# Attention: value products in two 64-column halves, key sums on GpSimd, a head's preparation spread over its steps

### Which function is being tuned?

```python
def block(bi):                                   # 128 queries at a time
    s = jnp.einsum('bhqd,bhkd->bhqk', qb, k).astype(jnp.float32) * scale
    s = s + (dq[..., :, None] - d_cum[:, :, None, :])
    s = jnp.where(mask, s, NEG_INF)
    p = jax.nn.softmax(s, axis=-1)
    return jnp.einsum('bhqk,bhkd->bhqd', p.astype(v.dtype), v)
...
y = jnp.concatenate([y_r, y_a], axis=-1) @ w_out[l]
res = DEEPNORM_ALPHA * x.astype(jnp.float32) + gate[:, None, :].astype(jnp.float32) * y.astype(jnp.float32)
```

### What does the change do?

The even key tile's product goes to partitions 0 to 63 of `psO` and the odd one's to partitions 64 to 127, each with 64 columns of weights; the ones column is gone. The softmax sums come from GpSimd, which adds the tiles of exponentials elementwise into `total`. At a chunk's end TensorE turns both `ot` (now 128 rows) and `total`, VectorE adds the two halves, sums the 128 partial sums of each query, and divides. There are four `pt` tiles. The splits of the next head are spread over steps 0 to 10, its first pass over steps 2 to 16 with two or three chunks to a step. All DMAs are issued by SyncE. The weights' gate is no longer applied to the weight pieces but, in `out2`, to each product tile by one more VectorE operation; five pieces instead of six are made ready during attention.

```diff
-EARLY2 = 6
+EARLY2 = 5
...
+    FIRST = [(0, 0)] * 2 + [(1, 2) if p % 3 else (1, 1) for p in range(2, 17)] + [(0, 0)] * 3
...
+    M_END, M_TURN = 16, 17
+    ACT_SPLITS, DVE_SPLITS = {0: 0, 1: 1, 3: 2, 5: 3, 7: 4, 9: 5}, {0: 0, 1: 1, 4: 2, 6: 3, 8: 4, 10: 5}
...
-        pt = [sb(f"t_prob{n}", [P, 2, CH]) for n in range(2)]
-        ot, spare = sb("t_out_turned", [VD, CH]), sb("t_spare", [P, 1])
+        pt = [sb(f"t_prob{n}", [P, 2, CH]) for n in range(4)]
+        ot = sb("t_out_turned", [P, CH])
+        total = [sb(f"t_key_sums{n}", [P, CH]) for n in range(2)]
...
+                def add_keys(h, p):
+                    qc, kt, off = pairs[p]
+                    to, x = total[qc % 2], pt[p % 4]
+                    g.wait_ge(S["prob"], h * NPR + p + 2)
+                    if kt == 0:
...
+                        g.tensor_tensor(to[:], x[:, 0, :], x[:, 1, :], ALU.add).then_inc(S["summed"], 1)
+                    else:
+                        g.wait_ge(S["summed"], h * NPR + p + PTS)
+                        g.tensor_tensor(to[:, off:CH], to[:, off:CH], x[:, 0, off:CH], ALU.add).then_inc(S["added"], 1)
+                        g.wait_ge(S["added"], h * (NPR - NCH) + p - qc)
+                        g.tensor_tensor(to[:, off:CH], to[:, off:CH], x[:, 1, off:CH], ALU.add).then_inc(S["summed"], 1)
...
                     for e in range(2):
-                        o = max(off, (kt + e) * P - qc * CH)
-                        mm = pe.matmul(psO[:, o:CH], va[n][:, kt + e, 0:VD], pt[p % 2][:, e, o:CH],
-                                       start=(kt + e == 0), stop=(kt + e == 4 * qc + 3), skip_group_check=True)
+                        o = 0 if kt == 0 else max(off, (kt + e) * P - qc * CH)
+                        mm = pe.matmul(psO[e * HD2:(e + 1) * HD2, o:CH], va[n][:, kt + e, :], pt[p % 4][:, e, o:CH],
+                                       start=(kt == 0), stop=(kt == 4 * qc + 2), skip_group_check=True)
...
-                        mm = pe.transpose(turned_y[:, t, :], ot[:, t * P:(t + 1) * P], s.ident[0:VD, 0:VD])
+                        mm = pe.transpose(turned[:, t, :], ot[:, t * P:(t + 1) * P], s.ident[:])
+                    mm.then_inc(S["x_turned"], 1)
+                def turn_sums(h, qc, before):
+                    pe.wait_ge(S["summed"], h * NPR + last_of[qc] + 1 + PTS)
+                    pe.wait_ge(S["x_read"], before)
+                    for t in range(4):
+                        mm = pe.transpose(turned[:, t, :], total[qc % 2][:, t * P:(t + 1) * P], s.ident[:])
...
                         act.wait_ge(S["pv"], h * NPR + p + 1)
-                        act.activation(pt[p % 2][:, :, off:CH], psS[p % 2][:, :, off:CH], ACT.Exp,
+                        act.wait_ge(S["summed"], h * NPR + p + 1)
+                        act.activation(pt[p % 4][:, :, off:CH], psS[p % 2][:, :, off:CH], ACT.Exp,
...
+                def add_halves(before):
+                    v.wait_ge(S["x_turned"], before + 1)
+                    v.reduce_sum(both, turned.rearrange("p t (u d) -> p t d u", d=HD2), axis=AX_X).then_inc(S["x_read"], 1)
+                def normal(h, qc, before):
+                    v.wait_ge(S["x_turned"], before + 1)
+                    v.reduce_sum(den[:], turned, axis=AX_X).then_inc(S["x_read"], 1)
...
@@ out2: VectorE, for each token tile @@
-                    v.scalar_tensor_tensor(xx[:], xx[:], ALPHA, acc[t % 2][:].rearrange("p h c -> p (h c)"), ALU.mult,
-                                           ALU.add).then_inc(S["res"], 1)
+                    v.tensor_tensor(gated_acc[:], acc[t % 2][:].rearrange("p h c -> p (h c)"), gate[:], ALU.mult).then_inc(S["res"], 1)
                     v.wait_ge(S["res"], t + 1)
+                    step(v.scalar_tensor_tensor(xx[:], xx[:], ALPHA, gated_acc[:], ALU.mult, ALU.add))
```

More of the change, by code:

```diff
@@ L1779, in attention @@
     NCK = len(chunks)
-    M_FROM, M_PER = 6, 4
-    M_TURN = M_FROM + NCK // M_PER
-    TURNS = NCH + 1
+    FIRST = [(0, 0)] * 2 + [(1, 2) if p % 3 else (1, 1) for p in range(2, 17)] + [(0, 0)] * 3
+    first_from = lambda p: sum(sum(x) for x in FIRST[:p])
+    M_END, M_TURN = 16, 17
+    ACT_SPLITS, DVE_SPLITS = {0: 0, 1: 1, 3: 2, 5: 3, 7: 4, 9: 5}, {0: 0, 1: 1, 4: 2, 6: 3, 8: 4, 10: 5}
+    assert first_from(NPR) == NCK and first_from(M_END + 1) == NCK
+    TURNS = 2 * NCH + 1
     with ExitStack() as ctx:
@@ L1798, in attention, with first, turns_before, last_turns_before @@
         psS = [kit.psum(ctx, f"t_psS{n}", [P, 2, CH]) for n in range(2)]
-        psO = kit.psum(ctx, "t_psO", [VD, CH])
+        psO = kit.psum(ctx, "t_psO", [P, CH])
         psX = kit.psum(ctx, "t_psX", [P, CH])
-        turned_y = psX[:, 0:4 * VD].rearrange("p (t d) -> p t d", d=VD)
+        turned = psX[:].rearrange("p (t d) -> p t d", d=P)
         S = kit.sems("t_", ("tables_in", "ready", "ones", "other_ones", "act_split", "dve_split", "pool_split", "first_km", "first", "first_read", "max",
-                            "x_turned", "x_read", "logits", "prob", "pv", "out_read", "spare", "gate_in", "w_in", "w_gated", "w_hi", "w_lo"))
-        row_in = [kit.sem(f"t_rows_loaded{n}") for n in range(2)]
+                            "x_turned", "x_read", "logits", "prob", "pv", "added", "summed", "normal", "out_read", "w_in", "w_hi", "w_lo"))
+        row_in, km_in = ([kit.sem(f"t_{m}_loaded{n}") for n in range(2)] for m in ("rows", "first_rows"))
         max_in = [kit.sem(f"t_max_loaded{n}") for n in range(2)]
         dve = Tally(kit.sem("t_dve_chain"))
-        NP = NH2 // 2
+        NP, PTS = NH2 // 2, 4
         def beside(h):
-            return not isinstance(h, int)
+            return not isinstance(h, int) or h == 1
+        def first(h):
+            return isinstance(h, int) and h == 0
+        def turns_before(h, qc, which):
+            return h * TURNS + 1 + 2 * qc + which
+        def last_turns_before(h, which):
+            return h * TURNS + 8 + which
         def walk(eng, head):
-            with eng.Fori(0, NP - 1) as i:
+            for n in range(2):
+                head(n, 0, n, False)
+            with eng.Fori(1, NP - 1) as i:
                 for n in range(2):
@@ L1824, in head @@
                 def head(h, i, n, last):
+                    if first(h):
+                        raw_head(1)
                     if not last:
-                        sp.wait_ge(S["act_split"], 6 * h + 6)
-                        sp.wait_ge(S["dve_split"], 6 * h + 6)
-                        load_head(sp, a, kq, h + 1)
-                    if beside(h):
-                        sp.wait_ge(S["w_lo"], h + 1)
-                        sp.dma_start(piece[:].unsqueeze(1), a["w_out_2"][:, bass.ds(h, 1), :]).then_inc(S["w_in"], 16)
+                        sp.wait_ge(S["pv"], h * NPR + PTS)
+                        if first(h):
+                            sp.wait_ge(S["other_ones"], 8)
+                        rows(h + 1, 1 - n)
+                    if first(h):
+                        maxima(0, 1)
+                    if beside(h):
+                        sp.wait_ge(S["w_lo"], h)
+                        sp.dma_start(piece[:].unsqueeze(1), a["w_out_2"][:, bass.ds(h - 1, 1), :]).then_inc(S["w_in"], 16)
+                    if not last:
+                        if not (isinstance(h, int) and h == NH2 - 2):
+                            raw_head(h + 2)
+                        maxima(1 - n, h * TURNS + 8)
                 walk(sp, head)
@@ L1834, in _ @@
             def _(g):
[L1835 to L1840, removed]
                 def first_lows():
@@ L1862, in _ @@
                                       pt[0][HD2:HD2 + 4, 0, :]).then_inc(S["other_ones"], 1)
-                g.wait_ge(S["other_ones"], 8)
-                maxima(0, 0, 1)
-                g.wait_ge(S["gate_in"], 16)
+                for _ in range(PTS):
+                    g.nop().then_inc(S["summed"], 1)
                 def head(h, i, n, last):
[L1867 to L1873, removed]
+                    for p in range(NPR):
+                        add_keys(h, p)
                 walk(g, head)
@@ L1938, in head @@
                             logits(h + 1, i + n, 1 - n, 0)
[L1939 to L1942, removed]
+                        m, (some, more) = first_from(p), FIRST[p]
+                        if not last:
+                            first_pass(h + 1, i + n, 1 - n, range(m, m + some))
                         values(h, n, p)
+                        if p == 0 and not first(h):
+                            turn_out(h - 1, NCH - 1, last_turns_before(h - 1, 0))
+                        if p == 1 and not first(h):
+                            turn_sums(h - 1, NCH - 1, last_turns_before(h - 1, 1))
                         for qc in range(NCH - 1):
                             if p == last_of[qc] + 1:
-                                turn_out(h, qc, qc)
-                        if beside:
-                            first_pass(h + 1, i + n, 1 - n, range(m + M_PER // 2, m + M_PER))
```

(55 more changed lines are left out.)

96 lines of the change are left out of this document (56 added, 40 removed).

### Where does the old version spend its time?

The page is one execution under the profiler, slowest core; times in us unless marked ns, Lnnn a source line. Parts: engine busy times, 40 slices in busy tenths (PEclk is TensorE's granted clock), DMA queues, the critical chain, the costliest instruction groups (busy, mean ns, idle before and its releaser), DMA issues. The chain is left out here.

```text
span 3378.5 us, 37778 instructions
## 1 busy us (share of the span) xinstructions
PE 3167.3 (94%) x14940; PEld 2512.8 (74%) x14940; DVE 1618.8 (48%) x1907; ACT 968.0 (29%) x1784; POOL 343.3 (10%) x181
## 2 busy tenths in 40 slices
PE   8999999998999969978999969999999799999898
PEld 8788888876888847767888858888877455555577
DVE  4645543576024436875444443243343565554365
ACT  4422221101211116633222231233223334433310
POOL 0000000000022213552000000000000201000012
PEclk9999999998999979998999989999999699999899
DMA  6122323432246665754333342222123412210242
GB/s 216 44 61 64 115 85 128 153 109 88 83 165 203 221 182 191 241 188 139 124 118 112 112 159 66 89 99 94 56 94 99 97 39 51 63 38 7 94 131 100
DMA packets 213150, 381.47 MB, mean 113 GB/s; under 512 B 18826, under 2 KB 140426, under 8 KB 205093
## 3 DMA queue, kind: packets, MB, share of 16 engines
q1 hardware_dynamic: 193382, 347.47, 31.6%
q10 hardware_dynamic: 17296, 26.88, 2.3%
q0 software_dynamic: 2336, 5.21, 0.7%
HBM read 250.29 MB, written 129.08 MB: 112 GB/s over the span
## 5 line engine op out<-in xcount | busy, mean ns | idle before, releaser
L670 PE MATMUL p_ps<-hmT_hi,p_w_hi 128*128 128x512 f32 x1312 | 525.5, 401 | 15.9 <-ACT p_work L375 13.0
L670 PE MATMUL p_ps<-hmT_lo,p_w_hi 128*128 128x512 f32 x1312 | 512.1, 390 | 0.0
L670 PE MATMUL p_ps<-hmT_hi,p_w_lo 128*128 128x512 f32 x1280 | 500.4, 391 | 0.0
L1757 PE MATMUL p_ps<-h2T_hi,p_w_hi 128*128 128x512 f32 x800 | 326.8, 408 | 24.0 <-DVE h2T_lo L1614 24.0
L1757 PE MATMUL p_ps<-h2T_lo,p_w_hi 128*128 128x512 f32 x800 | 313.7, 392 | 0.0
L670 PEld LDWEIGHTS p_ps<-hmT_hi,p_w_hi 128*128 128x128 f32 x1312 | 247.5, 189 | 71.7 <-issue 17.6
L1757 PE MATMUL p_ps<-h2T_hi,p_w_lo 128*128 128x512 f32 x768 | 300.0, 391 | 0.0
L670 PEld LDWEIGHTS p_ps<-hmT_lo,p_w_hi 128*128 128x128 f32 x1312 | 247.5, 189 | 49.3
L670 PEld LDWEIGHTS p_ps<-hmT_hi,p_w_lo 128*128 128x128 f32 x1280 | 241.0, 188 | 51.8
L1919 PE MATMUL t_psO<-t_prob,t_v 128*65 128x512 f32 (+3 forms) x640 | 260.5, 529 | 0.9 <-DVE t_out_turned L2029 0.2
L1976 ACT ACTIVATE t_prob<-t_psS 128x1024 f32<-128x1024 f32 (+1 forms) x160 | 150.0, 938 | 307.8 <-PE t_psS L1907 177.6
(11 more groups left out here) (375 smaller groups left out, 5732.6 us busy)
## 6 DMA issues: line engine op xcount, KB each, us to landing
p_w_raw<-in_w_in SPq DMA_DIRECT2D x66, 512.0 KB, 6.0
p_spare<-scratch_xs_tok SPq DMA_DIRECT2D x34, 512.0 KB, 4.4
p_spare<-in_wada ACTq DMA_DIRECT2D x32, 512.0 KB, 5.7
scratch_xs_tok<-p_work SPq DMA_DIRECT2D x8, 1152.0 KB
p_work<-scratch_b_tok SPq DMA_DIRECT2D x34, 256.0 KB, 5.0
p_work<-in_wada SPq DMA_DIRECT2D x16, 512.0 KB, 4.5
p_work<-in_x SPq DMA_DIRECT2D x16, 512.0 KB, 3.7
scratch_dT<-p_work SPq DMA_DIRECT2D x8, 1024.0 KB, 5.9
```

Source lines behind the costliest of these rows:

```text
L670: mm = pe.matmul(PS[:, c, 0:width], wt[n][:, q, :], xx[:, q, cols], start=(q == 0 and j == 0), stop=(q == KT - 1 and j == len(terms) - 1))
L1757: mm = pe.matmul(ps[:, c, :], wt[n][:, q, :], xx[:, q, c * CH:(c + 1) * CH], start=(q == 0 and j == 0), stop=(q == KT - 1 and j == len(ter ...
```

### What were the times without the change?

| what | before |
|---|---|
| profiled execution: its own time | 3380.37 us |
| its span | 3378.5 us |
| TensorE (PE) busy | 3167.3 us, 94% |
| attention's value products, first to last start | 2673.8 to 3156.2 us |
| in the stretch 2800 to 2900 us, busy: PE, VectorE, ScalarE, GpSimd | 97.69, 58.80, 42.66, 7.49 us |
| granted clock in that stretch | 1.00 |
| stretch 3100 to 3200 us (end of attention, start of `out2`): PE busy, granted clock | 83.35 us, 0.91 |

### What was predicted before the run?

TensorE was taken to bound attention; 6.9 us saved a head less about 2.3 us for transposes left net 4.5 us a head, 36 us in all; less 3 us for the output stage, 33 us off 3387.6: 3354 us, range 3300 to 3405.

### What happened to the run time?

The kernel now needs 1.4% more time.

The kernel after takes 3433.6 us (3431.53 to 3437.09, four runs), the kernel before 3383.98 us beside it: a ratio of 1.0142, 95% interval 1.013 to 1.0155, so 50 us slower. The profiled executions span 3433.2 and 3378.5 us, 54.7 us apart.

| stretch | before | after | difference |
|---|---|---|---|
| up to attention's first value product | 2673.8 us | 2674.9 us | 1.1 |
| attention's value products | 482.4 us | 502.8 us | 20.4 |
| of that, TensorE at the half clock | 0.0 us | 61.4 us | |
| up to the output stage's first product | 19.6 us | 25.8 us | 6.2 |
| the output stage's products | 191.1 us | 217.0 us | 25.9 |

A forecast was written before the change was run, and what follows sets the result against it.

The forecast's parts named there:

- pairing the value products: Attention's value products: a full pair takes three pass times instead of four, 6.9 us saved a head.
- transposes, sums, schedule in attention: Attention: more and wider transposes cost about 2.3 us a head; VectorE's sums, 5.5 us a head, lie off the path.
- output stage, its start included: Output stage: 3 us charged, with one more weight piece to prepare and the added multiply mostly hidden.
- The added multiply hides behind the products, 3 us in all: Output stage: the multiply is hidden save in the last tile; 3 us charged with one more weight piece to prepare.
- Passes are issued in order, so three pass times instead of four: Attention's pairs: only the even tile's second pass overlaps the odd tile's first, 6.9 us saved a head.
- the two-pass case: Attention's pairs: if even the halves' first passes overlapped, two pass times a pair, GpSimd the limit, about 3305 us.
- GpSimd's 44 us a head: Attention: GpSimd's adds of probability tiles take some 44 us a head with waits, below TensorE's new 56 us.
- Transposes cost 2.3 us a head, the rest is off the path: Attention: transposes double and widen from 65 to 128 columns, about 2.3 us a head; VectorE's 5.5 us is off the path.
- GpSimd's price: Attention: GpSimd's adds cost about 1.2 us per 512 columns, half of the 2.358 us for 1024.
- Saved TensorE time is saved time: Attention: unwritten assumption that TensorE time saved shortens the kernel in full; the forecast had no clock term.

### Why was the prediction wrong?

I had forecast 3354 us, a gain of 33 us; the kernel became 50 us slower, from 3383.98 to 3433.6 us.

**The main cause is work beside the value products that I had called hidden, and a clock that no longer stays full.** In the profiled executions, 54.7 us apart, 27 us lie in the output products and their tail, lengthened by one added VectorE operation (without it the kernel was 28 us shorter there), 6 us in the step from attention to that stage, and 20 us in attention. Those 20 us are a balance: pairing the products saves about 62 us at the full clock, the sums and the new schedule cost about 52 us at the full clock, and 61 us at the half clock cost about 31 us, all three estimates from the traces' half-clock times. In the terms of the forecast:

| term | forecast | measured |
|---|---|---|
| pairing the value products | -55 us | about -62 us at the full clock |
| transposes, sums, schedule in attention | +18 us | about +52 us at the full clock |
| output stage, its start included | +3 us | +33 us |
| lower clock in attention | none | about +31 us |

So three terms of the forecast's sum failed, each by about 30 us, and the pairing, whose working it had wrong too, came out a little better than forecast.

**"The added multiply hides behind the products, 3 us in all": wrong by a factor of nine.** With the multiply alone taken out of the kernel after, the output products took 190.1 us instead of 217.0 us (191.1 us before the change) and the tail 11.5 instead of 12.8 us: 28 us. I had priced the operation against TensorE's time per tile and not followed VectorE's order. VectorE alternates, tile after tile, between finishing one tile and making the operands of the next ones. The multiply adds 1.22 us for each tile, 19.5 us in all. The residual addition, which read PSUM and now reads SBUF twice, went from 1.22 us to between 1.22 and 2.42 us, 1.89 us in the mean, beside GpSimd's bias addition, 10.8 us in all. Together they make up the 29.8 us more that VectorE works in the stage, and the stage is 25.9 us longer. About 10 of these come through the clock: TensorE idles 16 us more and is at the half level for 27.8 instead of 3.2 us, and both go back when the multiply is taken out. TensorE's waits for the gated operands grew from 13.0 us in 2 waits to 23.0 us in 10 (engine and line, what it waited for; us in total, times, longest):

```profile
PE o_psG L2363 <- DVE o_gated L2286: 23.0, 10, 6.6
```

Without the multiply they were 12.5 us in 2 waits. How the 28 us divide between the multiply and the slower addition wasn't tested, since both were taken out together.

**"Passes are issued in order, so three pass times instead of four": wrong in the good direction.** The four passes' recorded starts lie at 0.00, 0.01, 0.48 and 0.49 us: both passes of one half run beside both of the other. A full pair takes 1.01 us, two pass times and a change of layout, instead of about 1.72 us. Pairing alone, put on the kernel before, made it 36 us faster (3346.4 us). I had named the two-pass case but expected about 3305 us from it. By its own pass times it saves 110 us in attention, of which 62 us are there at the full clock. Leaving the odd tile's product out altogether, with as many pass times and no halves, saved 90 us, beside 12 us more idle time of TensorE. The 27 us between the two, 0.17 us a pair, are the layout's price, which I had left out there, as I had the clock's. Two slips in the working change little: 16 transposes of 65 columns a head that become 32 of 128 cost 2.6 us by the forecast's own rate and not 2.3 us, and GpSimd's 44 us a head would not have been the limit in the two-pass case, where TensorE still needed about 49 us.

**"Transposes cost 2.3 us a head, the rest is off the path": the term was too small, and VectorE is on the path.** Against pairing alone, the full change's attention is longer by 52 us at the full clock, 6.5 us a head. Both have about as much half-clock time (61 and 65 us), so their profiled times can be compared as they are: 50 us, of which 30 us is TensorE standing idle (47.5 against 17.8 us) and 21 us is TensorE's own work, the wider and doubled transposes above all (busy 44.2 instead of 13.5 us, partly under other work). The idle time is 24.8 us of matmuls waiting for VectorE's maxima (none with pairing alone, where only weight loads waited, 0.8 us at the longest), 10.2 us waiting until VectorE has copied out the tile `psO` that the value products write (1.0 us with pairing alone) and 12.2 us at the heads' starts (10.5 us). Taking single parts out of the kernel after shortened attention at the full clock by 18 us (the turned sums and their VectorE sum), 16 us (the spread of the first pass) and 10 us (GpSimd's additions). I can't say that these add up, since each was taken out alone, and the last is no larger than the estimate's error. That VectorE's two new operations of 0.68 us per chunk hold up that copy is borne out: with one of them and its transposes gone, the wait for it fell from 10.2 to 2.3 us. That they hold up the maxima is not: those waits grew to 36.2 us in the same kernel. Why is open. GpSimd's price was right (forecast 1.2 us per 512 columns, measured medians of 1.27 us), and leaving nearly all of its work out made the kernel 28 us slower, so it isn't the limit within attention. It is one at the very end: the last transposes of the sums wait 3.74 us for its last addition, and without its additions the step to the output stage took 22.3 instead of 25.8 us (19.6 us before the change).

```profile
3183.27 1.00 PE L1968 MATMUL t_psX<-ident,t_key_sums 128*128 128x128 f32 x4 [3.74 <-POOL t_key_sums L1894]
```

**"Saved TensorE time is saved time": this step wasn't written down, and it failed.** Before the change TensorE's clock was full in all of attention. In one profiled execution each of all eight kernels whose value products take less of TensorE's time, the change's own among them, it was at the half level for 46 to 162 us of attention:

| kernel | attention | of it at the half clock |
|---|---|---|
| before | 482.4 us | 0.0 us |
| after | 502.8 us | 61.4 us |
| after, without the output stage's multiply | 520.9 us | 103.5 us |
| after, without GpSimd's additions | 540.8 us | 158.3 us |
| after, sums neither turned nor added up | 535.2 us | 161.6 us |
| after, first pass packed in ten steps | 531.3 us | 150.9 us |
| before, with the pairing alone | 452.4 us | 65.1 us |
| before, pairing and an earlier first pass | 455.7 us | 62.3 us |
| before, only the even tile's product | 415.5 us | 45.7 us |

Two kernels with less work than the change were 28 and 31 us slower than it. The kernel that makes only the even product has no column halves and its clock falls too, so the array's layout isn't needed for that. In these traces nearly all falls come right behind a wait of TensorE of 1.4 us or more, and the kernel before, once attention is under way, has none longer than 1.33 us. But such a wait doesn't always bring a fall: of the 26 in the attention of the kernel after, nine were followed by one and 17 were not. And taking the 2.1 us waits away from the paired kernel left two falls in the profiled execution, one of them of 47.8 us behind no wait over 0.9 us. In two other runs of that same kernel, 3330.32 and 3337.23 us against 3355.26 and 3356.22 us, the mean granted clock was as high as in the kernel before (0.968 and 0.966 against 0.958 and 0.959), so executions of one program can differ by 26 us, and their clock with them. What exactly the clock follows stays open. So does why the same attention code has 61 us at the half clock in one kernel and 104 us in another; the two differ in the output stage's code alone, and the four runs of each agree within 6 us.

### What carries over to other kernels?

Where TensorE runs almost without a pause, read its granted clock first: work taken off it is gained in full only if the clock stays up, and it must be looked up in a trace, not assumed. Compare variants by time at the full clock as well as by total, or a removal that helps looks like a loss; but that figure is an estimate, good to some 10 us here. Look at the granted clock of every run and not only of the profiled one: one kernel had 0.958 and 0.968. And an operation added to an engine that is 60% busy isn't hidden by that: follow that engine's order from the result it waits for to the operand it owes, and note when an operand moves from PSUM to SBUF while GpSimd works.

### What did the runs show of the hardware?

- Two float32 products of 64 columns of weights, with outputs in partitions 0 to 63 and 64 to 127, run fully side by side: four passes of 512 columns in 1.01 us, of which 0.15 us is beyond the two pass times.
- Going into and out of that layout costs about 0.17 us for a pair by comparison with a kernel that has as many pass times without it. By the spacing of the recorded starts, 0.09 us of delay lies ahead of the pair and 0.15 us within and behind it.
- TensorE's clock can stay at its half level for 47.8 us while matmul records, whose ends are modelled, cover the whole stretch.
- Four runs of one program had mean granted clocks of 0.968, 0.966, 0.958 and 0.959, and took 3330.32, 3337.23, 3355.26 and 3356.22 us.
- A VectorE operation on 128x1024 float32 with both inputs in SBUF took 2.42 us instead of 1.22 us beside a GpSimd addition; with one input in PSUM it took 1.22 us.
- GpSimd adds 128x512 float32 tiles in 1.27 us in the median, up to 2.33 us.
